# 1/rms kept in the PSUM bank for the feed-forward and final norms, and the fourth tile's last norm ordered behind the last SiLU

### What is the reference?

```python
def rmsnorm(x, g):
    xf = x.astype(jnp.float32)
    y = xf * lax.rsqrt(jnp.mean(xf * xf, axis=-1, keepdims=True) + EPS) * g.astype(jnp.float32)
    return y.astype(x.dtype)

def conv_ffn(x, w_up, conv_w, conv_b, w_down):
    u = causal_dwconv(x @ w_up, conv_w, conv_b)
    gate = u[..., :D_FF]
    val = u[..., D_FF:]
    return (jax.nn.silu(gate) * val) @ w_down

def reference(x, ...):
    ...
    for i in range(DEPTH):
        mixer = mixers[i % N_MIXERS]
        x = x + mixer(rmsnorm(x, mix_norms[i]), *mix_params[i])
        x = x + conv_ffn(rmsnorm(x, ffn_norms[i]), *ffn_params[i])
    return rmsnorm(x, final_norm)
```

### What does the change do?

In norms built with `nx["act"]` (tiles 3 and 4 of the first feed-forward norm, all later norms), Ln and Exp run in place in the PSUM bank that holds the mean, and VectorE's multiplies read 1/rms from the bank instead of from the SBUF buffer `rst`. GpSimd's three multiplies of a final norm still read `rst`, so a final norm has a second Exp that fills it, ahead of the one into the bank. For tile 3 of the final norm the Ln also lists the last SiLU's output as an input, and so runs behind it. The one-element Exp after the last SiLU is taken out.

```diff
@@ -893,6 +893,7 @@
             sq2, rst, acc = nx["sq"], nx["rstd"], nx["acc"]
             tail = final and k == 4
             last = KC - 1
+            wide, wkey = (banks[nx["bank"]()], "B%d" % nx["bank"]()) if nx["act"] else (rst, "nrstd")
 
             def step(kc):
                 def f():
@@ -917,6 +918,14 @@
                 b2 = last % len(sq2)
                 if not tail:
                     MM(banks[bk][:, 0:n], invd_bf[:], sq2[b2][:, 0:n], True, True, ["nsq%d" % b2, "invd"], ["B%d" % bk])
+                if nx["act"]:
+                    B = banks[bk][:, 0:n]
+                    hold = ["sg%d" % ((upc[0] - 1) % 2)] if final and k == 3 else []
+                    ACT(B, B, AF.Ln, ["B%d" % bk] + hold, ["B%d" % bk], bias=EPS)
+                    if final:
+                        ACT(rst[:, 0:n], B, AF.Exp, ["B%d" % bk], ["nrstd"], scale=-0.5, glue=True)
+                    ACT(B, B, AF.Exp, ["B%d" % bk], ["B%d" % bk], scale=-0.5, glue=True)
+                    return
                 ACT(rst[:, 0:n], banks[bk][:, 0:n], AF.Ln, ["B%d" % bk], ["nrstd"], bias=EPS)
                 ACT(rst[:, 0:n], rst[:, 0:n], AF.Exp, ["nrstd"], ["nrstd"], scale=-0.5, glue=True)
 
@@ -935,7 +944,7 @@
                         o, wk = X[:, kc, a:b], rk
                     else:
                         o, wk = XN[k][:, kc, off:off + n], ["XN%d_%d" % (k, kc)] + xnkeys
-                    STT(o, X[:, kc, a:b], vec[:, gcol + kc:gcol + kc + 1], rst[:, 0:n], ALU.mult, ALU.mult, rk + ["nrstd", "vec"], wk)
+                    STT(o, X[:, kc, a:b], vec[:, gcol + kc:gcol + kc + 1], wide[:, 0:n], ALU.mult, ALU.mult, rk + [wkey, "vec"], wk)
                 return f
 
             def halo():
@@ -1271,8 +1280,6 @@
                 if nxt_kind == "sconv":
                     pend.extend(dl)
                     prevdl = []
-        P.lbl = "preload"
-        ACT(dab[:, 0:1], sg[(upc[0] - 1) % 2][:, 0:1], AF.Exp, ["sg%d" % ((upc[0] - 1) % 2)], ["dab"])
         for f in prevdl:
             f()
             utick()
```

### What does the profiler show before the change?

The page is one execution under the profiler, slowest core; times in us unless marked ns, Lnnn a source line. Parts: engine busy times, 40 slices in busy tenths (PEclk is TensorE's granted clock), DMA queues, the critical chain, the costliest instruction groups (busy, mean ns, idle before and its releaser), DMA issues.

```text
span 1607.8 us, 29980 instructions; the slowest of 8 cores (1605.6 to 1607.8 us)
## 1 busy us (share of the span) xinstructions
PE 1534.8 (95%) x9947; PEld 918.0 (57%) x9947; DVE 1208.9 (75%) x2232; ACT 788.9 (49%) x1561; POOL 504.4 (31%) x567
## 2 busy tenths in 40 slices
PE   4998999999799999999999999999999999999995
PEld 2656777777455555555555555555555555555552
DVE  2627777766898778787789765588987788887887
ACT  2525656554754435344376422345543444444675
POOL 3224343502722222222254300123421222322465
PEclk9999999999999999999999999999999999999998
DMA  9980000005340700700600340520510510700125
GB/s 168 179 179 15 2 2 2 2 1 77 53 70 1 119 1 1 117 3 1 88 18 1 39 67 1 77 43 1 80 20 1 80 20 1 118 1 1 42 43 126
DMA packets 52264, 74.81 MB, mean 47 GB/s; under 512 B 2064, under 2 KB 40336, under 8 KB 52112
## 3 DMA queue, kind: packets, MB, share of 16 engines
q0 software_dynamic: 38272, 55.66, 23.5%
q1 hardware_dynamic: 13840, 17.23, 4.5%
HBM read 120.16 MB, written 8.39 MB: 80 GB/s over the span
## 4 chain that ended last, share of the span: by engine, by line
PE 87%; DVE 5%; issue 3%; ACT 2%; DMA 2%; POOL 1%; DVEq 0%; ACTq 0%; POOLq 0%
PE B L335 86%; DVE CX L365 2%; ACT SC L351 2%; DMA X<-xp 2%; PE B L339 1%; DVE SC L365 1%; DVE X L365 1%; DVE SC L355 1%; ACT L351 0%; DVE X L355 0%; DVE RA L355 0%; POOL SC L355 0%; POOL RA L372 0%; ACT RA L351 0%; POOL X L355 0%
## 5 line engine op out<-in xcount | busy, mean ns | idle before, releaser
L335 PE MATMUL B<-CX,RA 128*128 128x413 bf16 (+3 forms) x5760 | 993.3, 325 | 26.7 <-DVE SC L365 15.6
L335 PEld LDWEIGHTS B<-CX,RA 128*128 128x128 bf16 x5760 | 559.4, 98 | 408.4 <-issue 42.1
L365 DVE SCALAR_TENSOR_TENSOR SC<-B,vecs,SC 128x411 f32<-128x411 f32 (+1 forms) x880 | 550.8, 642 | 75.1 <-ACT SC L351 37.4
L355 POOL TENSOR_TENSOR SC<-SC 128x411 bf16<-128x411 bf16 (+7 forms) x353 | 341.3, 970 | 685.5 <-ACT SC L351 364.4
L351 ACT ACTIVATE SC<-B,vecs 128x411 f32<-128x411 f32 (+2 forms) x448 | 308.4, 692 | 426.4 <-PE B L335 422.8
L335 PE MATMUL B<-SC,RA 128*128 128x411 bf16 (+3 forms) x2372 | 426.2, 327 | 3.5 <-DVE X L355 1.3
L355 DVE TENSOR_TENSOR X<-X,B 128x411 f32<-128x411 f32 (+3 forms) x436 | 249.9, 581 | 102.9 <-PE B L335 99.9
L335 PEld LDWEIGHTS B<-SC,RA 128*128 128x128 bf16 x2372 | 229.5, 98 | 166.5 <-issue 4.8
L351 ACT ACTIVATE SC<-SC 128x411 bf16<-128x411 f32 (+9 forms) x502 | 204.7, 422 | 57.8 <-DVE SC L365 42.8
L351 ACT ACTIVATE SC<-B 128x413 f32<-128x413 f32 (+9 forms) x140 | 73.3, 524 | 169.1 <-PE B L335 158.2
L365 DVE SCALAR_TENSOR_TENSOR CX<-X,vecs,SC 128x411 bf16<-128x411 f32 (+4 forms) x184 | 136.6, 772 | 9.4 <-ACT SC L351 8.6
(11 more groups left out here) (67 smaller groups left out, 688.4 us busy)
## 6 DMA issues: line engine op xcount, KB each, us to landing
RA<-l_w_up POOLq DMA_DIRECT2D x10, 1536.0 KB, 19.9
RA<-l_w_down POOLq DMA_DIRECT2D x5, 1536.0 KB, 32.1
X<-xm SPq DMA_DIRECT2D x7, 1024.0 KB, 14.7
RA<-l_w_in POOLq DMA_DIRECT2D x7, 1024.0 KB, 17.5
RA<-l_w_up POOLq DMA_DIRECT2D x4, 1280.0 KB, 17.4
y<-X SPq DMA_DIRECT2D x3, 1644.0 KB, 10.2
X<-xp POOLq DMA_DIRECT2D x8, 512.0 KB, 31.2
RA<-l_w_in POOLq DMA_DIRECT2D x2, 2048.0 KB, 70.2
```

Source lines behind the costliest of these rows:

```text
L335: P.add("pe", lambda e: e.matmul(out, lhsT=lhsT, rhs=rhs, start=start, stop=stop), reads, writes, cost=cost or max(0.026, free(out) / 2400.0))
L355: P.add(eng, lambda e: e.tensor_tensor(out=out, in0=in0, in1=in1, op=op), reads, writes, cost=cost)
L365: P.add("dve", lambda e: e.scalar_tensor_tensor(out=out, in0=in0, scalar=scalar, in1=in1, op0=op0, op1=op1), reads, writes, cost=0.16 + 0. ...
```

### How fast was the old version?

| | us |
|---|---|
| median of 3 runs (lowest) | 1611.42 (1610.6) |
| profiled execution, its own time | 1609.34 |
| profiled span, slowest core (all cores) | 1607.8 (1605.6 to 1607.8) |
| TensorE matmul busy | 1534.8 (95%) |
| VectorE busy | 1208.9 (75%) |
| ScalarE busy | 788.9 (49%) |
| GpSimd busy | 504.4 (31%) |
| granted TensorE clock, mean | 0.992 to 0.994 |

### What did the forecast say?

The prediction took TensorE to bound the kernel where the change acts, so only its waits for VectorE and the tail could give time: 2.5 + 1.2 + 1 = 4.7 us off 1611.4, about 1607 us, range 1602 to 1612.

### What happened to the run time?

Change in run time: -0.78%.

The kernel after took 1598.38 us (median of 4) against 1611.01 us beside it (median of 4): a ratio of 0.9922, 95% interval 0.9909 to 0.9935, so 0.8% or 12.6 us faster. The forecast was 1607 us.

What follows compares the result with a forecast made beforehand.

Steps and rivals of the forecast that it cites:

- the direction: Whole kernel: faster, 1607 us against 1611.4, a change of 0.3%; faster by over 2% was given 0.02, within 2% 0.965.
- the mechanism of the final norms: Final norms: multiplies get shorter because GpSimd, working on X at the same moment, then meets VectorE less.
- the new price: VectorE's norm multiplies with 1/rms in PSUM: about 650 to 700 ns, the final norm's also, from 771 and 1252.
- what VectorE sheds: VectorE's busy time: about 13 us less in final norms and 8 in others, nearly all behind a busy TensorE.
- the term for TensorE's waits, 2.5 us: TensorE's waits for VectorE, 690 to 1590 us: convolution chains get through sooner, 2.5 us less of 7.8.
- The share of a third: Part of the 7.8 us of waits credited, as an extra Exp, 0.54 us, precedes each final norm's multiplies.
- the tail, 2.2 us: Behind the last up-projection: 1.2 us from holding back the fourth tile's Ln, 1 us from the last norm's multiplies.
- One of its two terms: Last norm in the tail: five multiplies end some 1.6 us sooner, less 0.54 for the Exp: 1 us gained.
- The other term: Fourth tile's last norm: with Ln held behind the last SiLU, TensorE's wait goes; last residual adds gain roughly 1.2 us.
- The way named for the other side: 17 norms: bank held until the last multiply and longer ScalarE chain delay convolutions' evictions, some 0.5 us each: 1615 us.

### Why the direction was right and the size wrong

**The main cause.** The kernel gained 12.6 us because VectorE's norm multiplies no longer stand still while GpSimd works. With both wide inputs in SBUF such a multiply took on average 630 to 640 ns beside an idle GpSimd and 1093 to 1339 ns beside a busy one; with 1/rms in PSUM it takes 635 to 638 either way. The convolutions' steps that free TensorE's banks queue behind these multiplies, and the waits of TensorE for them, from 427 to 1580 us, fell from 10.4 us in eleven to 2.0 in two. With only the operand put back into SBUF, in the new order, the kernel took 1610.9 us against 1611.1 before; with GpSimd's instructions cut to 4 columns it took 1597.5 us although the operand lay in SBUF.

The Trainium skill, "SBUF — State Buffer", section "Who interferes with whom", states that a VectorE instruction with two SBUF inputs contends with a GpSimd instruction that reads SBUF, that one with at most one such input, outside the modes that use two ports, does not, and that the contention is an exclusive lock. The trace agrees: with 1/rms in PSUM the multiplies took 636 ns beside a busy GpSimd, and with both wide inputs in SBUF each of the 42 that took over 750 ns ended 0.43 to 0.45 us after the end of a GpSimd instruction, as if most of its 0.63 us had to wait for that end.

**Right: the direction, the mechanism of the final norms, the new price.** The forecast had the multiplies at 650 to 700 ns in PSUM (636 measured) and named the meeting with GpSimd, for the final norms alone. It put what VectorE sheds at 13 us in final norms and 8 in others; by the sums of the groups it is 13.3 and 12.4.

**Wrong: the term for TensorE's waits, 2.5 us.** It was a third of the 7.8 us that TensorE waits for VectorE between 690 and 1590 us. Measured on all cores between fixed points, from tile 3's mean in the first feed-forward norm to that in the final norm, the gain was 12.15 us; what follows is the tail. Three steps of the term failed.
- The stretch that was looked at began at 690 us. The first feed-forward norm's tiles 3 and 4 are of the changed kind too, and run at 427 to 470 us: four waits, 2.6 us shown, 2.87 us gained.
- The share of a third was argued with the extra Exp ahead of the multiplies. That Exp is only in the final norms; nine of the eleven waits between 427 and 1580 us, 7.8 of 10.4 us (the same figure as the forecast's by chance), were in others, where nothing was added. With the operand changed in these alone the kernel took 1604.2 us, 7 us of the gain. In the final norms 0.5 us of Exp stood against five multiplies shorter by 0.6 each, and no wait was left there.
- The idle time shown was taken as the price of a wait. Up to the tail, 9.2 us of shown waits for VectorE went and 12.15 us were gained. In the one that was measured, 36 matmuls took 7.63 us with a wait shown as 0.60 and 6.52 without it, so that it cost 1.11.

Behind the small share stands a reading: the mean of 771 ns was taken as one price, 130 ns above the others. It was 640 for most and 1093 for the quarter that met GpSimd, and these came close together. Mostly TensorE then waited for the convolutions behind them. In tiles 0 to 2 of the second feed-forward norm it did not, and there the shorter multiplies gained nothing (0.01 us).

**Wrong: the tail, 2.2 us.** It gave 0.43. One of its two terms came out: for the last norm 1 us was forecast, and from the last mean matmul to the end the kernel gained 0.97. The five multiplies there fell from 4.91 us to 2.84, more than forecast, and GpSimd's three beside them from 3.32 to 2.63, which the forecast had unchanged. The other term failed. Holding the fourth tile's norm behind the last SiLU was credited with 1.2 us, and the part of the tail ahead of that matmul lost 0.53. Without the hold, and with the one-element Exp back, the PSUM operand alone has a tail of 23.72 us against 25.92 with it, so the hold takes about 2.2 us away; with the operand left in SBUF it made the tail 0.8 us longer. The 1.2 us that the last product held TensorE did go. A 3.5 us wait came in its place, since the last tile's mean needs the bank from which the fourth tile's multiplies still read; the forecast had named that bank as a danger for every norm and left it out of this term.

**The way named for the other side.** As the way to a slower kernel the forecast named the bank held until the last multiply, and a longer chain on ScalarE, each delaying the convolutions in 17 norms. The bank cost time once, at the end, where two norms follow each other closely. Ahead of that, from 427 us on, TensorE waits neither for these multiplies nor for ScalarE.

### What carries over to other kernels?

Sort the durations of a VectorE form by whether GpSimd works at the same moment before its mean is taken as a price; where the two differ, putting one wide input in PSUM can cure it without moving work, as it did here. Look for the waits in every stretch that runs the changed code, and price them by the distance between two fixed points of both traces rather than by the idle time shown. A buffer moved into PSUM lives until its last reader: look for the next writer of that bank, most of all where the work thins out at the end.

### What was not expected of the hardware?

GpSimd gains as well: its multiplies of X took 1238 ns beside VectorE's SBUF form and 1013 beside the PSUM form. And the clash needs no more than short meetings of the two engines: GpSimd was busy 31% of the span, yet its overlap with about a quarter of the norm multiplies, and with most of the final ones, cost 12 us of 1611. Some of it is left: in the kernel after, 7 of the short convolution's 80 multiply-adds with both wide inputs in SBUF still took 1.10 us, the other 73 took 0.64; with GpSimd's instructions cut to 4 columns all 80 took 0.64.
